# A two-layer decoder step on one NeuronCore: the prompt attention's compressed scores moved ahead, small operations once per unit, three weight sets, and the layer norm's tail moved into the decode passes

## The chip, the cores and the metric

One core of one Trainium2 chip runs the whole program in one launch. Its engines are TensorE (PE), VectorE (DVE), ScalarE (ACT), GpSimd (POOL) and SyncE (SP); each executes its own instructions in order, and they wait for each other through semaphores. The metric is the device time of one execution in microseconds. Before the change it is 2290.55 us, the median of three runs (2290.11 to 2293.26).

## What is computed

Two layers (`DEPTH = 2`), each over a prompt of 512 tokens and over 8 decode sequences of 8 new tokens with 2048 tokens of past. A layer is

```python
h = rms_norm(x, attn_norm)
q, gates, k_c, v_c, k_s, v_s, k_w, v_w, u = in_projection(h, ...)      # u: the GLU half of the conformer convolution
kcmp = rms_norm(compress_rows(k_c, ...), kc_norm); vcmp = compress_rows(v_c, ...)
o = gates[0] * softmax(q kcmp) vcmp + gates[1] * softmax(q k_s, chosen blocks) v_s + gates[2] * softmax(q k_w, window) v_w
c = silu(layer_norm(dwconv31(u) + b))
x = x + concat(o, c) @ w_out
x = x + conv_ffn(rms_norm(x, ffn_norm))
```

There are 8 query heads in 2 key heads (4 groups), head width 64. The prompt has 8 blocks of 64 keys and the model chooses up to 16 of them, so for the prompt "chosen blocks" is plain causal attention, and so is the window of 512. Compression makes 31 rows of the prompt's keys and 127 rows of the past of each decode sequence, with a small two-layer network with GELU. All data is float32.

## The kernel before

A layer runs through these stages, the same order on every engine: `glu` (GLU and the 31 taps of the convolution, the taps on VectorE), `project` (queries, keys, values, gates), `compress`, `prompt`, `decode`, `mix` (w_out), `expand` and `contract` (the feed-forward part). There is no planner. Each engine has its own list of calls, written out by hand, and the order on an engine is the order of that list.

**compress.** TensorE (`compress`, L633) turns the query and key heads, then makes the compressed rows of three jobs: the prompt (31 rows) and decode sequences 0 and 1 (127 rows each). A job's product with the first weights is `hidden(l, b, n)` (L629, n=0 for keys and 1 for values, 16 matmuls in 32 instructions), its GELU is VectorE's `gelu_in` (L1334 to L1338), ScalarE's `tanhed` and VectorE's `gelu_out` (L1344), its product with the second weights is `second` (L581). The keys are then normed (`key_means`, `key_norm`) and turned (`keys_T`, L601), and ScalarE copies them out of PSUM (`keys_kept`, `values_kept`, L920, the line of every plain copy). The last things before the prompt stage are `hidden(l, 1, 1)`, its GELU and `second` for sequence 1.

**prompt.** The prompt's attention is 16 units v = 4 g + t: g is one of 4 head groups, t one of 4 tiles of 128 queries. A unit handles two heads h (one per key head) and two branches e (chosen, window) over n = 128 (t+1) keys. Its steps before the change:

- TensorE `scores(v)`: 4 matmuls over n columns into PSUM banks 0 to 3 (L673) and one over 62 columns for the compressed keys into bank 4 (L674).
- VectorE `mask(v, h)` for each h: 31 compressed scores (L1406) and two times n scores (L1409), each added to its mask with the maximum kept, then a small operation (L1412), `masked`.
- ScalarE `exps(v, h)`: three exponentials with their sums (L1061).
- VectorE `weight(v, h)`: three small steps on three sums (L1419 to L1421), then three products (L1424), `p_ready`.
- TensorE `turn(v)`: 4 (t+1) transposes (L690) in groups of four into PSUM banks 6 and 7 by turns, and two for the compressed weights (L694). ScalarE copies each bank (L920), `pt_kept`.
- TensorE `weigh(v)`: products with the values (L708) and with the compressed values (L710) into bank 5. ScalarE `out_kept(v)` copies it to catT.

The loops stand so: TensorE does scores(v+1), weigh(v-1), turn(v); VectorE weight(v, 0), mask(v+1, 0), weight(v, 1), mask(v+1, 1); ScalarE out_kept(v-1), then for each h the copies of turn(v) and exps(v+1, h). There are two sets of weight buffers (PB) and of turned weights (PT). scores(v+1) waits until both heads of v are masked.

After unit 15 come the last steps of the conformer's layer norm and SiLU: for each of 4 channel tiles of 576 columns ScalarE's tanh (L1099), VectorE's scale (L1440) and multiply (L1441). Then VectorE copies the decode queries into QB, eight copies (L1452), and signals `qb_made`, for which TensorE's `decode` waits.

**decode.** Four passes p of two sequences each. TensorE: scores over the chosen pages (L746), the window (L752), the new keys and the compressed keys (L756, L759); then, in passes 0 to 2, the compression of the next two sequences (b2 and b2+1) between the steps of this one; transposes of the weights (L732); weighing (L794), `pv_done`; in passes 0 to 2 `sample_second(b2+1, 1)` (L581) and `keys_T` (L601); and last, behind `o_ready`, the transpose of the output (L808). VectorE's combination of the three branches (L1515 to L1517) waits for `pv_done` and signals `o_ready`. ScalarE's last calls of such a pass are `values_kept` and `keys_kept` for b2+1 and the copy of the output. Then the next pass begins.

SP issues loads in its own written order: in `compress` pages for decode sequences, the key pages and the window of pass 0 (`fetch_keys`, `fetch_window`); after `o_kept` 16 the new values of pass 0 (four reads of 4 KB, L324 and L325), and after `qb_made` the window of pass 1. POOL gathers the values of a pass after `o_kept` 16.

Of the kernel before, what the change touches and what calls it, by code (L numbers as in the profile page):

```python
# [11 lines left out]
ALU = mybir.AluOpType  # L12
# [4 lines left out]
P = 128  # L17
# [41 lines left out]
def host_tables():  # L59
# [14 lines left out]
    cmpm = np.zeros((P, 4, NCP), f)  # L74
    seen = np.ones((P, 4), f)
    for t in range(4):
        end = np.arange(NCP) * CHUNK + 31
        cmpm[:, t] = np.where(end[None, :] <= (t * P + q)[:, None], 0, NEG)
        seen[:, t] = (t * P + q) >= 31
# [18 lines left out]
BANKS = [3, 3, 5, 5]  # L98
# [47 lines left out]
def build(nc, I, O):  # L146
    ctx = ExitStack()
    with ctx:
        def sb(name, shape, dt=F32):
# [13 lines left out]
        cmpm = sb("cmpm", [P, 4 * NCP])  # L163
# [44 lines left out]
        thl = [rC[:, 4096 + 576 * i:4672 + 576 * i] for i in range(2)]  # L208
# [10 lines left out]
        PB = [[rA[:, 512 * i:512 * (i + 1)] for i in range(4)], [Z[:, i, 0:512] for i in range(4)]]  # L219
        PC = [rA[:, 2048 + 32 * i:2048 + 32 * i + NCP] for i in range(4)]  # L220
        PT = [[a.rearrange("p (k n) -> p k n", n=P) for a in b] for b in (
              [rA[:, 2176 + 512 * i:2688 + 512 * i] for i in range(4)] + [rA[:, 4224:4480]],
              [rB[:, 4096 + 512 * i:4608 + 512 * i] for i in range(3)] + [rC[:, 9976:10488], rC[:, 10488:10744]])]
# [31 lines left out]
                 "kct_made kct_kept kz_made vct_kept sc_made masked exped p_ready pt_made pt_kept o_made o_kept ks_in vs_in "  # L255
# [28 lines left out]
        def _(sp):  # L284
# [54 lines left out]
            for l in range(DEPTH):  # L339
# [27 lines left out]
                fetch_window(l, 0)  # L367
# [3 lines left out]
                fetch_cmp(l, 3)  # L371
                sp.wait_ge(*count("o_kept", 16))
# [126 lines left out]
        def _(pe):  # L499
# [133 lines left out]
            def compress(l):  # L633
# [22 lines left out]
                keys_T(NCP)  # L656
                hidden(l, 1, 1)
                sample_second(l, 1, 0, CG[0])
                sample_second(l, 1, 1, CG[0])
                pe.wait_ge(sh["vct_kept"], NJOB * l + 3)  # L660

            def prompt(l):

                def scores(v):
                    g, t = v // 4, v % 4
                    if v:
                        pe.wait_ge(*count("masked", 2))
# [3 lines left out]
                    for e in range(2):  # L671
                        for h in range(2):
                            mm(ps[:, 2 * e + h, 0:n], q[h], KT[hp[h], e, 0:n], start=True, stop=True)  # L673
                    mm(ps[:, 4, 0:2 * NCP], QT[:, g, t * P:(t + 1) * P], KcT[4][:, 0:2 * NCP], start=True, stop=True).then_inc(sh["sc_made"], 1)  # L674

                def next_bank():
                    seen_of["pt_kept"] += 1
                    if seen_of["pt_kept"] > 2:
                        pe.wait_ge(sh["pt_kept"], seen_of["pt_kept"] - 2)
                    return 6 + seen_of["pt_kept"] % 2  # L680

                def turn(v):
                    t, pb = v % 4, PB[v % 2]
                    for h in range(2):
                        pe.wait_ge(*count("p_ready"))
# [6 lines left out]
                    bank = next_bank()  # L692
                    for h in range(2):
                        ins = tr(ps[0:NCP, bank, h * P:(h + 1) * P], PC[2 * (v % 2) + h], ident[:, :])  # L694
                    ins.then_inc(sh["pt_made"], 1)

                def weigh(v):
                    t, pt = v % 4, PT[v % 2]
# [4 lines left out]
                    for e in range(2):  # L703
                        for k in range(t + 1):
                            j = e * (t + 1) + k
                            for h in range(2):
                                c = KVB + (3 + 2 * e) * P + HD * h
                                mm(out[h], Z[:, k, c:c + HD], pt[2 * h + j // 4][:, j % 4, :], start=j == 0, stop=False)  # L708
                    for h in range(2):
                        ins = mm(out[h], Vc[4][0:NCP, HD * h:HD * (h + 1)], pt[4][0:NCP, h, :], start=False, stop=True)  # L710
# [12 lines left out]
                pe.wait_ge(*count("masked", 2))  # L723
# [935 lines left out]
```

## Time and profile before

| | |
|---|---|
| median of 3 runs | 2290.55 us |
| profiled execution | 2291.77 us, span 2289.9 us |
| PE, PEld, DVE, ACT, POOL busy | 90%, 69%, 52%, 17%, 5% |
| mean granted TensorE clock | 0.940 |
| chain that ended last | PE 82%, DVE 9%, ACT 6%, all else 1% each or less |
| largest lines of the chain | L826 26%, L518 24%, L629 9%, L542 8%, L708 2%, L794 2% |
| HBM | 90 GB/s over the span |

PE stands for TensorE's matmuls and PEld for its weight loads, which overlap them. One float32 matmul is two PE instructions, a transpose is one. A row of instructions in order of time has start, length, engine, line, operation, what it writes and reads, and its form; `x8` means eight merged instructions; what stands in brackets is the idle time of the engine before it and what ended it. Instructions that follow each other on an engine overlap by a little, so the distance between their starts is shorter than their length.

### The profile page before, as it was taken

Reading aid. Unit: us, or ns where it says so; the run is one execution under the profiler, and the core shown is the slowest. Engines: PE = TensorE matmul, PEld = TensorE weight load, DVE = VectorE, ACT = ScalarE, POOL = GpSimd, SP = SyncE. Lnnn points to the kernel's source line nnn. Section 1 sums busy time; section 2 is a strip of 40 time slices with the busy share of each in tenths; the row PEclk is TensorE's granted clock in tenths of the full one; section 3 lists DMA queues with packets and bytes.
Section 4 is the critical chain, followed back from the end, with each engine's and each line's share of the span. In section 5 each row is a group of like instructions: output and inputs, shape, how many; then the busy total and the mean of one; then the engine's idle time right before and its main releaser. Section 6 shows DMA issues by size and latency. Waiting matters only on the chain.

```text
span 2289.9 us, 26753 instructions
## 1 busy us (share of the span) xinstructions
PE 2062.4 (90%) x9934; PEld 1577.3 (69%) x9934; DVE 1186.1 (52%) x3038; ACT 386.6 (17%) x1081; POOL 107.6 (5%) x206
## 2 busy tenths in 40 slices
PE   4999778898779999999989977878979799999999
PEld 3767645676657777777767666546757577777777
DVE  1898476444146666620039984664450467666000
ACT  1012166212110000000000122661220100000000
POOL 0001030000000000000000021100000000000000
PEclk8998688899889999999999986889989899999999
DMA  5202360465111222111222034005722022221122
GB/s 215 71 16 85 92 213 1 130 189 181 53 64 56 76 90 74 55 67 73 88 111 68 1 94 140 2 2 174 228 97 90 28 74 85 81 74 57 60 76 67
DMA packets 111173, 200.27 MB, mean 87 GB/s; under 512 B 14402, under 2 KB 82627, under 8 KB 105795
## 3 DMA queue, kind: packets, MB, share of 16 engines
q1 hardware_dynamic: 103618, 167.01, 21.9%
q0 software_dynamic: 5024, 29.01, 3.6%
q10 hardware_dynamic: 2400, 2.53, 0.3%
q8 instruction: 79, 1.29, 0.2%
q14 instruction: 52, 0.42, 0.1%
HBM read 190.81 MB, written 15.94 MB: 90 GB/s over the span
## 4 chain that ended last, share of the span: by engine, by line
PE 82%; DVE 9%; ACT 6%; issue 1%; DMA 1%; POOL 1%; ACTq 1%; DVEq 0%
PE ps L826 26%; PE ps L518 24%; PE ps L629 9%; PE ps L542 8%; PE ps L708 2%; PE ps L794 2%; PE ps L887 2%; PE ps L746 1%; ACT rA L1061 1%; ACT rC L1061 1%; PE ps L614 1%; PE ps L690 1%; PE ps L673 1%; ACT rB L920 1%; ACT rA L920 1%
## 5 line engine op out<-in xcount | busy, mean ns | idle before, releaser
L518 PE MATMUL ps<-rC,rB 128*128 128x288 f32 x1232 | 300.1, 406 | 0.0
L518 PEld LDWEIGHTS ps<-rC,rB 128*128 128x128 f32 x1232 | 234.1, 190 | 64.7
L1249 DVE SCALAR_TENSOR_TENSOR catT<-XC,par,catT 128x512 f32<-128x512 f32 x240 | 180.4, 752 | 8.3
L1607 DVE TENSOR_TENSOR xT<-xT,ps 128x576 f32<-128x576 f32 x16 | 12.1, 754 | 329.0 <-PE ps L518 294.0
L518 PE MATMUL ps<-rA,WR 128*128 128x288 f32 x512 | 128.5, 415 | 20.4 <-DVE rA L1221 20.4
L518 PEld LDWEIGHTS ps<-rA,WR 128*128 128x128 f32 x512 | 99.6, 195 | 49.2 <-issue 21.2
L826 PE MATMUL ps<-catT,rD 128*128 128x288 f32 x528 | 131.8, 406 | 0.3 <-DVE rD L1569 0.3
L826 PE MATMUL ps<-catT,XC 128*128 128x288 f32 x528 | 131.8, 406 | 0.3
L518 PE MATMUL ps<-catT,WR 128*128 128x288 f32 x512 | 130.0, 414 | 1.1 <-ACT catT L920 1.1
L826 PE MATMUL ps<-rA,rB 128*128 128x288 f32 x368 | 101.1, 419 | 28.8 <-DVE rA L1221 26.0
L629 PE MATMUL ps<-WR,rD 128*128 128x254 f32 x512 | 120.8, 394 | 0.0
L826 PEld LDWEIGHTS ps<-catT,XC 128*128 128x128 f32 x528 | 100.2, 190 | 29.4 <-issue 1.9
L826 PEld LDWEIGHTS ps<-catT,rD 128*128 128x128 f32 x528 | 100.2, 190 | 28.7 <-issue 1.2
L518 PEld LDWEIGHTS ps<-catT,WR 128*128 128x128 f32 x512 | 99.2, 194 | 29.4 <-ACT catT L920 1.5
L826 PE MATMUL ps<-rA,WR 128*128 128x288 f32 x448 | 117.8, 406 | 0.0
L629 PEld LDWEIGHTS ps<-WR,rD 128*128 128x128 f32 x512 | 99.8, 197 | 16.8 <-issue 0.3
L1160 ACT ACTIVATE rD<-rD 128x592 f32<-128x592 f32 x44 | 30.7, 697 | 465.7 <-DVE rD L1593 465.7
L826 PEld LDWEIGHTS ps<-rA,rB 128*128 128x128 f32 x368 | 71.8, 196 | 50.5 <-issue 26.9
L920 ACT ACTIVATE rC<-ps 128x326 f32<-128x326 f32 (+8 forms) x154 | 57.8, 399 | 260.1 <-PE ps L542 158.8
L826 PEld LDWEIGHTS ps<-rA,WR 128*128 128x128 f32 x448 | 85.1, 190 | 23.5
L542 PE MATMUL ps<-rB,rA 128*128 128x326 f32 (+1 forms) x320 | 89.8, 438 | 4.4 <-DVE XC L1232 4.4
L629 PE MATMUL ps<-rD 128*128 128x254 f32 x384 | 86.3, 380 | 0.0
(269 smaller groups left out, 3079.7 us busy)
## 6 DMA issues: line engine op xcount, KB each, us to landing
WR<-in_w_up SPq DMA_DIRECT2D x56, 512.0 KB, 3.7
rB<-in_w_down SPq DMA_DIRECT2D x16, 1408.0 KB, 6.1
WR<-in_kvc SPq DMA_DIRECT2D x128, 128.0 KB
rB<-in_ksT SPq DMA_DIRECT2D x256, 64.0 KB, 1.9
rB<-in_w_up SPq DMA_DIRECT2D x32, 512.0 KB, 4.4
rD<-in_kvc SPq DMA_DIRECT2D x96, 128.0 KB, 2.3
WR<-in_w_glu SPq DMA_DIRECT2D x16, 512.0 KB, 5.2
WR<-in_w_out SPq DMA_DIRECT2D x16, 512.0 KB, 3.6
```

The costliest lines, as they stand in the source:

```text
L518: ins = mm(ps[:, bank + hf, 0:HN], w[:, k * P:(k + 1) * P], rhs[:, k, hf * HN:(hf + 1) * HN], start=k == 0, stop=k == K - 1)
L542: ins = mm(ps[0:m, 4 * (t % 2) + ch, 0:CHW], hT[:, k, t * P:t * P + m], w[:, at * CHW:(at + 1) * CHW], start=k == 0, stop=k == KD - 1)
L614: ins = mm(ps[:, 4 + 3 * n, 0:2 * NCP].rearrange("p (h r) -> p h r", h=2), w1[n][:, j, :], xt[:, j % NPAIR, :, j // NPAIR:j // NPAIR + NCP ...
L629: ins = mm(ps[:, 4 + 3 * n, 0:2 * NCS].rearrange("p (c h) -> p c h", h=2), w1[n][:, j, :], rhs, start=j == 0, stop=j == 15)
L708: mm(out[h], Z[:, k, c:c + HD], pt[2 * h + j // 4][:, j % 4, :], start=j == 0, stop=False)
L794: ins = mm(ob[e][:, 0, col:col + P], PTS[j // 12][0:rows, j % 12, 64 * e:64 * (e + 1)], value(e), start=start, stop=stop)
L826: ins = mm(ps[:, bank, 0:HN], w[:, k, :], h[:, k, :], start=k == 0, stop=k == 3)
L887: ins = mm(ps[:, hf, 0:HN], WD[:, 0, f * P:(f + 1) * P], actT[:, f, hf * HN:(hf + 1) * HN], start=f == 0, stop=f == FT - 1)
L920: return act.activation(out, in_, ACT.Copy)
L1061: ins = act.activation(p, p, ACT.Exp, bias=st[:, c + 3 + e:c + 4 + e], scale=SCALE, accum_out=st[:, c + 6 + e:c + 7 + e])
L1160: act.activation(thf[f % 2][:, 0:FO_W], gcf[f % 2][:, 0:FO_W], ACT.Tanh, scale=0.5).then_inc(sh["ff_tanh"], 1)
L1249: stt(yc[:, 0:SEQ], xc[:, k:k + SEQ], w, yc[:, 0:SEQ], ALU.mult, ALU.add)
```

## The change

- **Compressed scores.** A new `cmp_scores` in TensorE's compress stage computes those of all 16 units at once into banks 0 and 1, and VectorE's `cmp_max` and `cmp_weight` and one ScalarE exponential over 1024 columns make the weights; `cmp_turned` turns them with 8 transposes into CT8. The units' L674, L694 and L1406 and the compressed exponential and product are gone. The mask table has 32 columns for a query tile, and the compressed values are made four times, in the four quarters of the partitions.
- **Once per unit.** `mask`, `exps`, `weight` and `turned_p` handle both heads in one call with one signal.
- **Three weight sets.** PB has three sets (the third in XC, where the window of decode pass 0 was loaded), PT one; turned weights go through three PSUM banks. TensorE runs scores(v+2), weigh(v-1), turn(v); ScalarE copies turn(v), then exps(v+2), then out_kept(v-1); VectorE mask(v+1), weight(v).
- **Norm's tail.** Channel tile p is done in decode pass p, its tanh on ScalarE before the wait for `ot_made`, its two VectorE steps before the wait for `pv_done`.
- **QB** is copied at the end of VectorE's compress stage. SP loads the window of pass 0 once 44 banks of the prompt stage are turned (unit 14).

```diff
-BANKS = [3, 3, 5, 5]
+BANKS = [2, 2, 4, 4]
...
                 fetch_keys(l, 0)
-                fetch_window(l, 0)
                 sp.wait_ge(*count("qk_done", 5))
                 fetch_cmp(l, 2)
                 sp.wait_ge(*count("hid_made", 4))
                 fetch_cmp(l, 3)
+                sp.wait_ge(sh["pt_made"], 48 * l + 44)
+                fetch_window(l, 0)
...
             def prompt_second(l, n):
                 pe.wait_ge(sh["vct_kept" if n else "kct_kept"], NJOB * l + 1)
-                second(n, NCP, ps[0:NCP, 2 if n else 6, 0:P], prompt_pick, CG[0])
+                if n == 0:
+                    second(0, NCP, ps[0:NCP, 6, 0:P], prompt_pick, CG[0])
+                    return
+                pe.wait_ge(*count("cmp_g"))
+                for i in range(4):
+                    for h in range(2):
+                        ins = mm(ps[32 * i:32 * i + NCP, 2, h * HD:(h + 1) * HD], prompt_pick(CG[0][1], h), w2[:, HD:P], start=True, stop=True)
+                ins.then_inc(sh["cmp_out"], 1)
+
+            def cmp_scores(l):
+                pe.wait_ge(sh["kct_kept"], NJOB * l + 2)
+                for t in range(4):
+                    for g in range(G):
+                        o = 256 * (t % 2) + 64 * g
+                        ins = mm(ps[:, t // 2, o:o + 64], QT[:, g, t * P:(t + 1) * P], KcT[4][:, 0:64], start=True, stop=True)
+                ins.then_inc(sh["cs_made"], 1)
+
+            def cmp_turned():
+                pe.wait_ge(*count("cs_ready"))
+                for t in range(4):
+                    for i in range(2):
+                        ins = tr(ps[:, (4, 7)[t // 2], (2 * (t % 2) + i) * P:(2 * (t % 2) + i + 1) * P],
+                                 CS[:, 256 * t + P * i:256 * t + P * (i + 1)], ident[:, :])
+                ins.then_inc(sh["ct_made"], 1)
...
                 prompt_second(l, 1)
                 keys_T(NCP)
+                cmp_scores(l)
                 hidden(l, 1, 1)
                 sample_second(l, 1, 0, CG[0])
                 sample_second(l, 1, 1, CG[0])
+                cmp_turned()
...
                 scores(0)
                 keys_T(NCS)
+                scores(1)
                 pe.wait_ge(sh["kct_kept"], NJOB * l + 3)
+                pe.wait_ge(*count("ct_kept", 2))
                 for v in range(16):
-                    if v < 15:
-                        scores(v + 1)
+                    if v < 14:
+                        scores(v + 2)
                     if v:
                         weigh(v - 1)
                     turn(v)
...
                 for v in range(16):
+                    turned_p(v)
+                    if v + 2 < 16:
+                        exps(v + 2)
                     if v:
                         out_kept(v - 1)
-                    for h in range(2):
-                        turned_p(v, h)
-                        if v < 15:
-                            exps(v + 1, h)
-                    bank_kept(PT[v % 2][4][0:NCP], NCP)
                 out_kept(15)
-                act.wait_ge(*count("kv_out", 16 * 12))
-                act.wait_ge(*count("gates_out", 16))
-                for c in range(CT):
-                    act.wait_ge(*count("ln_made"))
-                    if c >= 2:
-                        act.wait_ge(*count("conv_done"))
-                    act.activation(thl[c % 2], catT[:, CT + c, :], ACT.Tanh, scale=0.5).then_inc(sh["ln_tanh"], 1)
-                act.wait_ge(*count("conv_done", 2))
...
                         values_kept(NCS, Vc[b2 % 4 + 1], 3)
                         keys_kept(NCS, KcT[b2 % 4 + 1])
+                    if p == 0:
+                        act.wait_ge(*count("ln_made", 4))
+                    else:
+                        act.wait_ge(*count("conv_done"))
+                    act.activation(thl, catT[:, CT + p, :], ACT.Tanh, scale=0.5).then_inc(sh["ln_tanh"], 1)
                     act.wait_ge(*count("ot_made"))
...
+            def cmp_max():
+
+                dve.wait_ge(*count("cs_made"))
+                for i in range(2):
+                    ins = tt(CS[:, 512 * i:512 * (i + 1)].rearrange("p (t u c) -> p t u c", t=2, u=8),
+                             ps[:, i, :].rearrange("p (t u c) -> p t u c", t=2, u=8),
+                             cmpm[:, 64 * i:64 * (i + 1)].rearrange("p (t c) -> p t c", t=2).unsqueeze(2).to_broadcast([P, 2, 8, 32]), ALU.add)
+                step(ins)
+                cs = CS.rearrange("p (u c) -> p u c", c=32)
+                step(dve.tensor_reduce(cst[:, 0:32], cs, X, ALU.max))
+                tt(cs, cs, cst[:, 0:32].unsqueeze(2).to_broadcast([P, 32, 32]), ALU.subtract).then_inc(sh["cs_max"], 1)
+
+            def cmp_weight():
+
+                dve.wait_ge(*count("cs_exped"))
+                cs, r = CS.rearrange("p (u c) -> p u c", c=32), cst[:, 32:64]
+                step(dve.tensor_reduce(r, cs, X, ALU.add))
+                step(ts(r, r, 1e-30, None, ALU.max))
+                step(dve.reciprocal(r, r))
...
+                tt(cs, cs, r.unsqueeze(2).to_broadcast([P, 32, 32]), ALU.mult).then_inc(sh["cs_ready"], 1)
...
                 gelu_out(0, NCS, 0)
+                cmp_max()
                 next_in(l, 2, 1, NCS)
+                cmp_weight()
                 gelu_out(1, NCS, 0)
                 key_means(NCS)
...
+                mask(0)
+                key_norm(NCS)
+                for v in range(16):
+                    if v < 15:
+                        mask(v + 1)
+                    weight(v)
...
                         key_means(NCS)
                         key_norm(NCS)
+                    y = catT[:, CT + p, :]
+                    dve.wait_ge(*count("ln_tanh"))
+                    step(ts(thl, thl, 0.5, 0.5, ALU.mult, ALU.add))
+                    tt(y, y, thl, ALU.mult).then_inc(sh["conv_done"], 1)
                     dve.wait_ge(*count("pv_done"))
```

## Rows read from the trace of the kernel before

**Rows 1.** Table by stretches: busy of each engine, clock, DMA share, GB/s.

```profile
290.70:412.80 122.10, 96.36 (x737) 64.45 (x737) 78.33 (x418) 75.24 (x272) 18.73 (x32) 0.85 0.31 98
...
1425.40:1542.60 117.20, 93.02 (x722) 62.17 (x720) 74.95 (x396) 72.75 (x259) 11.45 (x21) 0.86 0.06 16
...
291.80:308.80 17.00, 13.29 (x51) 7.67 (x53) 11.55 (x70) 8.78 (x37) 12.86 (x22) 0.50 0.64 194
...
312.00:340.00 28.00, 21.43 (x194) 14.34 (x192) 20.69 (x113) 19.29 (x70) 1.57 (x3) 1.00 0.90 297
```

**Rows 2.** Waits of VectorE in layer 0's prompt stage: total, times, longest.

```profile
DVE rA L1406 <- PE ps L674: 14.2, 13, 2.4
...
DVE st L1419 <- ACT rA L1061: 12.3, 7, 3.9
```

**Rows 3.** Groups by form, 312 to 412.8 us: busy, mean ns.

```profile
L1061 ACT ACTIVATE rC<-rC,st 128x512 f32<-128x512 f32 x16 | 11.4, 718 | 0.0
...
L920 ACT ACTIVATE rB<-ps 128x512 f32<-128x512 f32 x18 | 10.4, 591 | 3.3 <-PE ps L690 3.0
...
L1409 DVE CUSTOM_DVE_ANT_0 rC<-ps,causal 128x512 f32<-128x512 f32 x15 | 9.8, 686 | 0.0
...
L1424 DVE TENSOR_SCALAR rC<-rC,st 128x512 f32<-128x512 f32 x16 | 7.0, 480 | 0.0
...
L1061 ACT ACTIVATE rA<-rA,st 128x31 f32<-128x31 f32 x26 | 8.2, 317 | 0.0
```

**Rows 4.** TensorE's instructions in order of time, 334 to 340 us.

```profile
334.91 1.99 PE L673 MATMUL ps<-rC 64*128 64x512 f32 x8 [0.39 <-DVE st L1412]
...
337.53 1.09 PE L708 MATMUL ps<-rB,rC 128*64 128x128 f32 x16 [0.27 <-ACT rC L920]
...
338.56 0.43 PE L710 MATMUL ps<-rC 31*64 31x128 f32 x4
...
338.92 0.88 PE L690 MATMUL ps<-ident,rA 128*128 128x128 f32 x6
```

**Rows 5.** In order of time: end of layer 0's compression stage; a long reduction.

```profile
278.23 8.83 PE L629 MATMUL ps<-WR,rD 128*128 128x254 f32 x32
...
289.11 0.42 DVE L1344 SCALAR_TENSOR_TENSOR rC<-rC 128x254 f32<-128x254 f32 x1 [0.22 <-ACT rC L1000]
...
440.78 1.09 DVE L1485 TENSOR_REDUCE impv<-rA 128x30 f32<-128x900 f32 x1
```

**Rows 6.** In order of time: from layer 0's prompt stage to its first decode matmul.

```profile
415.13 0.68 ACT L1099 ACTIVATE rC<-catT 128x576 f32<-128x576 f32 x1 [0.88 <-DVE catT L1441]
...
417.46 0.45 DVE L1440 TENSOR_SCALAR rC<-rC 128x576 f32<-128x576 f32 x1
...
417.94 0.76 DVE L1441 TENSOR_TENSOR catT<-catT,rC 128x576 f32<-128x576 f32 x1
...
418.62 1.01 DVE L1452 COPY QB<-rC 64x64 f32<-64x64 f32 x8
...
419.88 6.15 PE L746 MATMUL ps<-rB,QB 128*64 128x512 f32 x16 [7.11 <-DVE QB L1452]
```

**Rows 7.** In order of time: end of layer 0's decode pass 0.

```profile
467.47 0.35 DVE L1515 TENSOR_SCALAR rA<-ps,st 128x128 f32<-128x128 f32 x1 [2.73 <-PE ps L794]
...
467.88 0.28 PE L601 MATMUL ps<-ident,KN 127*128 127x127 f32 x1
...
468.08 0.44 ACT L920 ACTIVATE rC<-ps 127x128 f32<-127x128 f32 x2 [5.53 <-PE ps L581]
...
468.65 0.33 PE L808 MATMUL ps<-ident,rA 128*128 128x128 f32 x1 [0.49 <-DVE rA L1517]
```

**Rows 8.** TensorE around pass 3, layer 0; then two stretches of L518.

```profile
561.95 3.65 PE L746 MATMUL ps<-rB,QB 128*64 128x512 f32 x16
...
593.81 0.33 PE L808 MATMUL ps<-ident,rA 128*128 128x128 f32 x1 [1.30 <-DVE rA L1517]
...
594.67:604.40 9.73, 9.73 (x33) 7.42 (x34) 0.00 (x0) 0.00 (x0) 0.00 (x0) 0.82 0.28 117
...
604.40:612.20 7.80, 7.80 (x33) 6.10 (x33) 0.77 (x2) 0.68 (x1) 0.00 (x0) 1.00 0.20 67
```

More of the change, by code:

```diff
@@ L77, in host_tables @@
         end = np.arange(NCP) * CHUNK + 31
[L78 removed]
+        cmpm[:, t, 0:NCP] = np.where(end[None, :] <= (t * P + q)[:, None], 0, NEG)
         seen[:, t] = (t * P + q) >= 31
@@ L207, in build @@
         Vc = [rC[:, o + P * (5 + i):o + P * (6 + i)] for i in range(5)]
-        thl = [rC[:, 4096 + 576 * i:4672 + 576 * i] for i in range(2)]
+        thl = rA[:, 3856:4432]
         wrf = WR[:, :, :, :].rearrange("p s k n -> p (s k n)")
@@ L1041, in compress @@
                 keys_squared(NCP)
-                values_kept(NCP, Vc[4], 2)
+                act.wait_ge(*count("cmp_out"))
+                for i in range(4):
+                    ins = copy(Vc[4][32 * i:32 * i + NCP, :], ps[32 * i:32 * i + NCP, 2, 0:P])
+                ins.then_inc(sh["vct_kept"], 1)
                 tanhed(CG[0][0], NCS)
-                act.activation(KcT[4][:, 0:2 * NCP], ident[:, 0:2 * NCP], ACT.Copy, scale=0.0).then_inc(sh["kz_made"], 1)
+                act.activation(KcT[4][:, 0:64], ident[:, 0:64], ACT.Copy, scale=0.0).then_inc(sh["kz_made"], 1)
                 act.wait_ge(*count("kct_made"))
@@ L1454, in decode, with prompt, mask, weight @@
                 ins.then_inc(sh["qb_made"], 1)
+            def prompt(l):
+                def mask(v):
+                    t, c, pb = v % 4, 12 * (v % 3), PB[v % 3]
+                    dve.wait_ge(*count("sc_made"))
+                    if v >= 3:
+                        dve.wait_ge(*count("pt_made", BANKS[(v - 3) % 4]))
+                    n = (t + 1) * P
+                    for h in range(2):
+                        for e in range(2):
+                            ins = dve.tensor_tensor_reduce(pb[2 * h + e][:, 0:n], ps[:, 2 * e + h, 0:n], causal[:, SEQ - n:SEQ],
+                                                           1.0, -3.0e38, ALU.add, ALU.max, st[:, c + 2 * h + e:c + 2 * h + e + 1])
+                    step(ins)
+                    ts(st[:, c + 4:c + 8], st[:, c:c + 4], -SCALE, None, ALU.mult).then_inc(sh["masked"], 1)
+                def weight(v):
+                    g, t, c, pb = v // 4, v % 4, 12 * (v % 3), PB[v % 3]
+                    dve.wait_ge(*count("exped"))
+                    r = st[:, c + 8:c + 12]
+                    step(ts(r, r, 1e-30, None, ALU.max))
+                    step(dve.reciprocal(r, r))
+                    gate = Z[:, t, GB0:GB0 + 24].rearrange("p (h q r) -> p h q r", h=2, q=G)[:, :, g, 1:3]
+                    step(tt(r.rearrange("p (h e) -> p h e", h=2), r.rearrange("p (h e) -> p h e", h=2), gate, ALU.mult))
+                    n = (t + 1) * P
+                    for i in range(4):
+                        ins = ts(pb[i][:, 0:n], pb[i][:, 0:n], st[:, c + 8 + i:c + 9 + i], None, ALU.mult)
+                    ins.then_inc(sh["p_ready"], 1)
+                mask(0)
[4 more added lines that the diff above has]
+                    weight(v)
+                count("pt_made", BANKS[1] + BANKS[2] + BANKS[3])
+            def decode(l):
+                s = st
+                sc = S[:, 2576:2576 + NCS]
                 dve.wait_ge(*count("gates_in", 256))
```

133 lines of the change are left out of this document (48 added, 85 removed).

## The prediction

> **What bounds the kernel now.** I read the page's shares first: TensorE is busy for 90% of the span, and the chain that ended last is 82% TensorE. That says where the time is, but not what this change is worth, since it works on one stage of each layer and its two borders. So I went to the table by stretches [rows 1]. The reader is to see three things in it. The prompt stage takes 122.1 us in layer 0 and 117.2 in layer 1, and in it TensorE's matmuls cover only 96 us and 93 us, VectorE 78 and ScalarE 75 of them: no engine is full, three take turns. Right behind it are 7.11 us in which TensorE does nothing [rows 6]. And the granted clock of the prompt stage is a mean of 0.85, a mixture of its two levels, 2.4 and 1.2 GHz.
>
> The waits of the prompt stage come next [rows 2]. VectorE stands 14.2 us before masking (L1406) for the last score matmul, and 12.3 us at L1419, the first step of a weight, for an exponential. So the unit's loop is serial: scores of the next unit, mask of head half 0, weight and mask of head half 1, masked, scores again, with a wait for an exponential that ScalarE reaches only behind its copies.
>
> **The prompt stage, 64 + 64 small steps less.** Durations are those of the largest unit (t=3, 512 keys) [rows 3, 4]; the smaller ones follow by columns. Scores: 8 instructions over 512 columns take 1.99 us, of which about 0.27 is the tail after the last one, so 1.71 of TensorE's time, and 0.43, 0.85, 1.28 for t=0 to 2. Turning: six 128-column transposes end after 0.88, which is 0.10 each and 0.43, 0.85, 1.28, 1.7 for the 4, 8, 12, 16 of a unit. Weighing: 16 instructions in 1.03 us (337.53 to 338.56), so 0.5, 1.0, 1.5, 2.0, and 0.36 for the compressed part, which stays. With 0.2 at each of three changes of kind the four units of a group cost TensorE 4.27 + 4.27 + 5.0 + 1.44 + 2.4 = 17.4 us. A group now takes 122.1/4 = 30.5 and 117.2/4 = 29.3 us.
>
> VectorE after the change, for t=3: four masks at 0.61 from start to start (0.686 less the 0.07 that neighbours overlap) and some 0.2 for the small step, 2.6 us; weights four times 0.40 and three small steps of 0.2, 2.2 us. The change removes the 31-column mask and weight and half of the small steps of every unit. ScalarE: four exponentials at 0.71 and four copies at 0.5 to 0.6, 5.1 us in the largest unit with the output copy. Both stay below TensorE over a group (about 14.5 and 15 us), and since the exponentials run two units ahead, the wait at L1419 goes. What is late next is the order on TensorE: scores(v+2) wait for masked(v+1), and scores, weighing and turning stand in one line behind that. Per unit the longer of TensorE's line and VectorE's (weight or scores, then mask): after v=t0 4.6 (TensorE), t1 4.8 (VectorE: scores 2.2 incl. handover, then the 2.6 mask), t2 3.7, t3 5.0, together 18.1 us. Three PSUM banks for four turned banks, and ScalarE being late at one of them, I put at 0.9 a group: 19 us, 76 a layer. Filling the line (first scores, two masks) and emptying it (last copies, last weighing) cost about 4 more, and the part at 1.2 GHz, where TensorE's line is twice as long (17 us at the start of the stage stand at 0.50 [rows 1]), another 4. So 84 us in layer 0 and 80 in layer 1: **-38 and -37**. Bounds: TensorE's own work without any wait, 4 x 17.4 + 3 = 73 (-49), and on the other side a loop with today's waits that only loses its small operations: on the path of a unit stand two 31-column masks and one weight at 0.1 to 0.15 from start to start, a short exponential at 0.3 [rows 3], the pair of compressed score matmuls at 0.4 and some 0.6 of small steps, 1.6 x 16 = 25 us, which leaves 97 (-25). I stay near the first, since a third weight set and the exponentials ahead take two of the three edges out of the loop.
>
> **The compression stage gets work [rows 5].** (a) hidden(1,1) starts at 278.23 as soon as the keys are turned. Now prompt_second has 12 more instructions (0.9 us), the scores wait for the copy of the keys (0.7), and 16 instructions with full weight loads follow (0.1 each at 2.4 GHz, 0.2 at 1.2): 3.2 us. (b) On VectorE the sum over 1024 columns, three small steps and the product over 1024 stand between gelu_in and gelu_out (L1344, 289.11), on which the stage's last matmuls wait. The reduction of 900 columns took 1.09, so 1.25 twice and 0.6: 3.1 us, all exposed, as TensorE is idle there. The larger half, cmp_max, lies beside the 8.8 us of hidden(1,1) and costs nothing; without that cover it would be 3.9. (c) Eight transposes before the first scores, 0.9 to 1.8: 1.3. Sum **+7.5 a layer**, bounds +5 and +9.
>
> **The border to decoding [rows 6].** The first decode matmul (L746) waits 7.11 us in front for QB, behind four tanh, scale and multiply steps and eight copies. All of that leaves: what stays is the copy of the last output, 0.45. **-6.65 a layer.** The matmuls that follow ran at 1.2 GHz, 16 in 6.15 us, where they take 3.65 in another pass [rows 8]: -2.5 if the clock stays up over a 0.45 pause, which I take at seven in ten: **-1.7**. Late next would be the window of pass 0, whose load SP now issues behind unit 14's transposes (1 MB, some 9 us ahead of its use) and the four small reads that SP issues after the last output copy, due 3.7 us later. I give it 0, up to +2. The values gathered by POOL have more than 30 us. QB's copies move beside TensorE's last compression work.
>
> **The norm's tail in the passes speaks against the change [rows 7].** In passes 0 to 2, ScalarE's tanh stands behind keys_kept of the second sequence, and that copy waits for a transpose which TensorE does after the weighing. VectorE's two steps stand before its wait for pv_done. Now VectorE starts L1515 at 467.47, at once behind the weighing, and TensorE turns the output at 468.65, 1.18 later. After: ScalarE's copies end at 468.52; tanh 0.68 and handover 0.1; scale and multiply 1.17 from start to end of their slot (L1440 at 417.46, its multiply at 417.94, the next at 418.62); then the same 1.18. That is 471.65, **3.0 later**, and TensorE has nothing else queued behind. In pass 3 there are no keys and the tail lies beside the weighing. Six pass ends (three a layer): **+18.1**. They now hold about 3.7 us without work of weight.
>
> The clock: at the end of pass 3 TensorE has a gap of 1.30 and one transpose (593.81) before work begins again at 594.67, and the next 9.73 us stand at a mean clock of 0.82, against 7.80 at 1.00 for the same 33 instructions [rows 8]. So 1.9 us were lost there, while today's ends of passes 0 to 2, with 0.49, lose nothing. For the new gaps of 3.7 I take 1.2 each, bounds 0 and 1.9: **+7**. The Trainium skill (TensorE: Matmul & The Clock Gate, Why this matters for your kernels) warns that an idle gap between bursts sends the array back to half rate; by that rule every one of the six ends would pay, and without it the sum would be 7 us lower. [...]
>
> **Sum.** Compression 2 x 7.5 = +15; prompt -38 - 37 = -75; border 2 x (-6.65 - 1.7) = -16.8; pass ends +18.1 + 7 = +25.1. Together -51.7. The profiled execution took 2291.77 (span 2289.9), 1.2 over the median of 2290.55, so 2240.1 by it and **2239** as a median.
>
> **Rivals.** All but the terms named are as in the sum, whose terms outside the prompt stage are +15 - 16.8 + 25.1 = +23.3.
> (A) TensorE's line runs without any wait and the gaps leave the clock alone: 122.1 to 73 and 117.2 to 73 in the prompt stages, -93, and 7 less at the ends: -77, **2214**. For it: the exponentials two units ahead leave only masked to wait for. Against: score banks have a single set, so a mask of 2.6 and its scores can't overlap.
> (B) The exchange goes on: the loop masked, scores, mask still sets the pace with today's waits and only the small operations go, -25 a layer: -50 + 23.3 = -27, **2264**. For it: VectorE's 14.2 us of waits are on just this edge. Against: weight(v) now lies beside scores(v+2).
> (C) The pass ends don't pay, because the tanh gets done beside the weighing: 25 off the sum, **2214**. For it: TensorE weighs for 5 us there, with ScalarE nearly idle. Against: ScalarE executes in order, and the copy ahead of the tanh needs a transpose that comes later.
> (D) Slower: the prompt stage falls to 1.2 GHz as a whole. TensorE's 15 us of array work a group become 30, with the changes of kind about 31, no less than a group takes now. Nothing is won there, the border's 3.4 for the clock neither: +23.3 + 3.4 = +27, **2318**. It decides from the point at which the stage gains less than the 11.7 us a layer that the rest costs, so above 110 us in layer 0. For it: the first 17 us stand at 0.50 today, after a pause that now grows by 3. Against: TensorE's work fills over 80% of the shorter stage, and the stretch 312 to 340, where it does 77%, is at 1.00 [rows 1].
>
> **Chances.** Forecast 0.52, A 0.13, B 0.20, C 0.10, D 0.05. The range holds the forecast, A, C and B with some 5 us on either side: 2207 to 2268; D is outside, and so is what A and C give together or B with dearer pass ends. Within 0.2% (4.6 us, about what can be told from no change) 0.03, faster 0.92, slower 0.05.
>
> **What would show it.** The prompt stage should measure 84 us and TensorE's transposes should hardly wait for VectorE; no wait at L746 for QB; at the first three pass ends of a layer the output transpose should come some 4.2 us behind L794's last matmul, with VectorE's multiply and ScalarE's tanh between; between gelu_in and gelu_out of the last job 3.1 us of VectorE. I am wrong if a unit's masks wait longer than its scores last, if the prompt stage stays above 95, or if the pass ends look as they do today.

## The result: 0.5% slower, and the profile after

The changed kernel took 2302.88 us (median of 5, 2302.79 to 2304.56) against 2291.05 us for the kernel before in the same session. The ratio is 1.0047, 95% interval 1.0034 to 1.0060: slower by 12 us where 52 us less were forecast, outside the range of 2207 to 2268.

The table by stretches of the changed kernel has a stretch and its length, then the busy time of TensorE (PE), its weight loads, VectorE, ScalarE and GpSimd, then the granted clock, DMA share and GB/s. Its rows are the prompt stage and the decode stage of layer 0, then the prompt stage of layer 1.

```profile
301.60:415.10 113.50, 81.68 (x674) 57.41 (x673) 58.05 (x258) 61.04 (x194) 16.52 (x30) 0.84 0.33 105
...
415.54:603.70 188.16, 158.24 (x1047) 123.42 (x1047) 83.63 (x240) 38.73 (x98) 12.16 (x14) 0.92 0.47 153
...
1440.70:1549.40 108.70, 76.24 (x674) 53.87 (x673) 58.13 (x258) 60.76 (x194) 15.43 (x27) 0.90 0.11 33
```

The same table of the kernel before follows for its decode stage of layer 0, which [rows 1] lacks, and for layer 1's prompt stage. The second line corrects [rows 1]: layer 1's prompt stage begins with the scores of unit 0 at 1419.91. At 1425.40, where I had put its start, the scores of the second unit were already running. So the stage is 122.7 us long and not 117.2.

```profile
419.88:594.67 174.79, 153.10 (x1046) 120.34 (x1046) 79.08 (x232) 36.37 (x94) 10.15 (x12) 0.95 0.49 158
...
1419.91:1542.60 122.69, 96.59 (x737) 64.95 (x737) 78.09 (x418) 75.28 (x272) 16.94 (x29) 0.84 0.10 29
```

The work did go: against [rows 1] VectorE's busy time in layer 0's prompt stage fell from 78.3 to 58.1 us and ScalarE's from 75.2 to 61.0, TensorE's from 96.4 to 81.7. Yet the stage is only 8.6 us shorter. The budget by stage is given in us against the kernel before. The compression stage is counted from the turning of the heads, for which TensorE waits (at 243.56 us after the change and 244.04 before, in layer 0), the others from the first score matmul, the last weighing and the first decode matmul, up to the first matmul of `mix`:

| | forecast a layer | layer 0 | layer 1 |
|---|---|---|---|
| compression stage | +7.5 | +11.4 | +11.7 |
| prompt stage | -38, -37 | -8.6 | -14.0 |
| pause before the first decode matmul | -6.65 | -6.7 | -6.7 |
| decode stage (clock at its start, pass ends) | +10.9 | +13.4 | +12.7 |

The columns of the layers add up to +13.2; the spans differ by 12.9 (2302.8 against 2289.9), most of the rest being the 0.5 us by which layer 0's compression stage starts earlier.

The waits tell what took the place of the old ones. In the prompt stage of layer 0 after the change (total, times, longest):

```profile
PE ps L731 <- ACT catT L946: 26.2, 15, 3.8
PE ps L700 <- DVE st L1474: 3.9, 3, 1.9
...
DVE rA L1471 <- PE ps L700: 15.9, 5, 4.9
```

L731 is the weighing (L708 before), L946 ScalarE's plain copy, and the copy that writes catT is `out_kept`. Before, the weighing never waited for it (L708 has only waits for turned weights). Now every weighing but the first does, 1.75 us in the mean, and VectorE, whose masks stand behind the scores that stand behind the weighing, waits 39.1 us in that stage (three rows of 15.9, 11.8 and 11.4) where it waited 14.2 for scores [rows 2]. The wait at the first step of a weight, 12.3 there and 5.1 in the other set of buffers, is 4.3 over all three sets, as forecast. In order of time, from the weighing of unit 4 to that of unit 5:

```profile
343.73 0.66 PE L731 MATMUL ps<-rA,rC 128*64 128x128 f32 x8 [1.24 <-ACT catT L946]
...
345.37 1.08 ACT L946 ACTIVATE rA<-ps 128x512 f32<-128x512 f32 x2 [1.79 <-PE ps L717]
...
346.34 0.72 ACT L1095 ACTIVATE rC<-rC,st 128x512 f32<-128x512 f32 x1
...
348.46 0.71 ACT L1095 ACTIVATE rC<-rC,st 128x512 f32<-128x512 f32 x1
...
349.17 0.26 ACT L946 ACTIVATE catT<-ps 128x128 f32<-128x128 f32 x1
...
349.57 1.98 PE L731 MATMUL ps<-rA,rC 128*64 128x128 f32 x16 [3.15 <-ACT catT L946]
...
352.10 2.82 PE L717 MATMUL ps<-ident,rA 128*128 128x128 f32 x12
```

The reader is to see a ring. A weighing starts at 343.73, and its output is ready some 1.0 us later. ScalarE, in its written order, first waits for the transposes of unit 5 behind that weighing and copies them (345.37), then does the four exponentials of unit 7, two ahead (346.34 to 349.17), and only then copies the output of unit 4. PSUM bank 5, into which all weighings go, is free at 349.43, and the next one starts at 349.57. The transposes of unit 6 (352.10) and the scores of unit 9 follow behind it. In this ring every step is serial: weighing, transposes, copies, exponentials, output copy. The waits also cost clock: the weighing at 349.57, behind an idle time of 3.15, ran at a granted clock of 0.50 and took 1.98 us for 16 instructions, which take 1.09 in the first row of the next profile.

### The profile page after: what moved, and what is told of

It is laid out like the page before. It is cut to its first block, busy times and chain, and to the rows that moved or that the text cites. A ratio compares the mean times of both kernels' runs of the same rounds, so it can differ in the third digit from the quotient of the medians.

```text
span 2302.8 us, 26213 instructions
## 1 busy us (share of the span) xinstructions
PE 2053.4 (89%) x9910; PEld 1578.9 (69%) x9910; DVE 1158.8 (50%) x2736; ACT 361.0 (16%) x933; POOL 106.2 (5%) x206
## 4 chain that ended last, share of the span: by engine, by line
PE 81%; DVE 9%; ACT 6%; issue 2%; DMA 1%; POOL 1%; ACTq 1%; DVEq 0%
PE ps L852 26%; PE ps L520 24%; PE ps L654 9%; PE ps L544 8%; PE ps L731 2%; PE ps L913 2%; PE ps L772 2%; ACT rA L946 2%; PE ps L820 1%; PE ps L639 1%; PE ps L717 1%; ACT rA L1095 1%; DMA pgi<-in_chunk_pages 1%; PE ps L511 1%; PE ps L700 1%
## 5 line engine op out<-in xcount | busy, mean ns | idle before, releaser
L852 PEld LDWEIGHTS ps<-rA,WR 128*128 128x128 f32 x448 | 85.1, 190 | 23.5
L731 PE MATMUL ps<-rA,rC 128*64 128x128 f32 x640 | 46.0, 293 | 52.6 <-ACT catT L946 52.6
L946 ACT ACTIVATE rC<-ps 128x326 f32<-128x326 f32 (+8 forms) x136 | 49.2, 386 | 266.3 <-PE ps L544 158.8
```

Source lines behind the costliest of these rows:

```text
L731: mm(out[h], Z[:, k, c:c + HD], PT[2 * h + j // 4][:, j % 4, :], start=j == 0, stop=False)
L852: ins = mm(ps[:, bank, 0:HN], w[:, k, :], h[:, k, :], start=k == 0, stop=k == 3)
L946: return act.activation(out, in_, ACT.Copy)
```

## The experiments

Ratios are to the kernel before, run in turns on the same chip; the brackets hold 95% intervals. Differences in us between two changed kernels set medians of different sessions side by side, in which the kernel before took 2291.1 to 2294.3 us, so they are good to about 3 us. "Prompt stage" is from here on the time from the first score matmul to the first decode matmul in layer 0: 129.2 us before, 113.9 after the change.

### The output copy first

```diff
                 for v in range(16):
+                    if v:
+                        out_kept(v - 1)
                     turned_p(v)
                     if v + 2 < 16:
                         exps(v + 2)
-                    if v:
-                        out_kept(v - 1)
```

> The changed kernel with one thing moved: ScalarE's out_kept(v-1) stands ahead of the copies of turn(v) and of exps(v+2), as in the kernel before, instead of behind them. Theory O (output copy): weigh(v) writes bank 5, which has one set, and waits for the copy of output v-1; that copy stands on ScalarE behind the copies of unit v and the exponentials of v+2, so the loop of the prompt stage is weigh, turn, four copies, four exponentials, output copy, all in series (26.1 us a group). TensorE's 1.75 us mean wait for catT goes, and the prompt stages fall from 113.5 and 108.7 us to 84 to 92: 2245 to 2260 in all, against 2303 of the changed kernel. Theory S (score banks): the loop masked, scores, mask sets the pace; the prompt stages stay above 105, 2295 or more.

Measured: 2251.1 us, 0.9816 (0.9799 to 0.9832). The prompt stage fell to 85.1 us in layer 0 and from 109.1 to 83.3 in layer 1. One call moved ahead of two others is worth 52 us, and theory O holds. The rows around the same units, the weighings of units 5 and 6:

```profile
340.21 1.09 PE L731 MATMUL ps<-rA,rC 128*64 128x128 f32 x16
...
341.60 1.31 PE L717 MATMUL ps<-ident,rA 128*128 128x128 f32 x10
...
342.38 0.26 ACT L946 ACTIVATE catT<-ps 128x128 f32<-128x128 f32 x1
...
344.60 1.53 PE L731 MATMUL ps<-rA,rC 128*64 128x128 f32 x24
```

The weighings are 4.4 us apart with scores and transposes between, and none of them waits: the output of the first is copied at 342.38, 2.2 us before bank 5 is written again. TensorE's two largest remaining waits in the stage are those that the forecast had named, `masked` and ScalarE's copies of turned weights:

```profile
PE ps L700 <- DVE st L1474: 5.6, 5, 1.9
PE ps L731 <- ACT rA L946: 2.1, 3, 0.8
```

### The norm's tail at the start of a pass

```diff
                 for p in range(NPR):
...
+                    if p == 0:
+                        act.wait_ge(*count("ln_made", 4))
+                    else:
+                        act.wait_ge(*count("conv_done"))
+                    act.activation(thl, catT[:, CT + p, :], ACT.Tanh, scale=0.5).then_inc(sh["ln_tanh"], 1)
                     act.wait_ge(*count("cmp_max"))
...
                     ts(sc, sc, s[:, 3:4], None, ALU.mult).then_inc(sh["pc_ready"], 1)
+                    y = catT[:, CT + p, :]
+                    dve.wait_ge(*count("ln_tanh"))
+                    step(ts(thl, thl, 0.5, 0.5, ALU.mult, ALU.add))
+                    tt(y, y, thl, ALU.mult).then_inc(sh["conv_done"], 1)
```

(and the same calls taken out of their places at the end of the pass)

> The changed kernel with the norm's tail moved inside a decode pass: ScalarE's tanh first in the pass, VectorE's two steps behind pc_ready, where it idles for 4.6 us. If the pass ends pay for standing behind keys_kept, as forecast: the wait before L834 returns from 3.3 to 0.5 us in passes 0 to 2, the decode stages fall from 188.2 and 187.5 us by 8.4 and by 3 to 5 more because the clock no longer falls behind the gap: 2279 to 2284. If the longer decode stage came from the clock at the border or from the window's late load, nothing changes: 2303.

Measured: 2276.8 us, 0.9914 (0.9895 to 0.9933), 26 us under the changed kernel, a little more than forecast. The decode stage of layer 0 is 174.6 us against 188.2, that of layer 1 173.0 against 187.5. In the changed kernel the end of pass 0 reads, beside [rows 7]:

```profile
461.24 0.45 ACT L946 ACTIVATE rC<-ps 127x128 f32<-127x128 f32 x2 [5.54 <-PE ps L583]
...
461.56 0.68 ACT L1163 ACTIVATE rA<-catT 128x576 f32<-128x576 f32 x1
...
462.28 0.46 DVE L1562 TENSOR_SCALAR rA<-rA 128x576 f32<-128x576 f32 x1 [4.39 <-ACT rA L1163]
...
464.63 0.33 PE L834 MATMUL ps<-ident,rA 128*128 128x128 f32 x1 [3.31 <-DVE rA L1567]
464.88 5.35 PE L772 MATMUL ps<-rB,QB 128*64 128x512 f32 x16
```

The last row is what the gap costs a second time: the 16 matmuls of the next pass take 5.35 us, where they take 3.65 behind a gap of 0.5 [rows 8]. The summary of what L834 waits for (total, times) has its weight loads and matmuls together for all eight passes of the two layers; in the changed kernel first, with the tail moved second:

```profile
  DVE rA L1567: 46.3, 16
```

```profile
  DVE rA L1567: 8.0, 8
```

### Both

The two edits together.

> Both of the edits of the two runs before: output copy first, and the norm's tail at the start of a pass. If the two are independent: the sum of their gains, 2222 to 2240. If the prompt stage's gain was held back by something that the pass ends also hold, less than the sum.

Measured: 2220.1 us, 0.9672 (0.9654 to 0.9690). That is 83 us under the changed kernel, against 52 + 26 = 78 for the two alone, so they are independent to within some 5 us. Prompt stage and decode stage of layer 0:

```profile
303.00:386.30 83.30, 71.24 (x676) 49.52 (x675) 57.91 (x258) 62.10 (x196) 16.80 (x30) 0.94 0.44 142
386.30:558.50 172.20, 150.51 (x1047) 119.81 (x1047) 83.61 (x240) 38.93 (x98) 12.19 (x14) 0.96 0.53 168
```

Both clocks are higher than in the changed kernel (0.84 and 0.92): less idle time comes back a second time as clock.

### The same position in the kernel before

```diff
                 for v in range(16):
-                    if v:
-                        out_kept(v - 1)
                     for h in range(2):
                         turned_p(v, h)
                         if v < 15:
                             exps(v + 1, h)
                     bank_kept(PT[v % 2][4][0:NCP], NCP)
+                    if v:
+                        out_kept(v - 1)
```

> The kernel before with out_kept(v-1) moved behind both heads' copies and exponentials of the same turn of the loop. Theory O: the position alone costs time, but less than in the changed kernel, since scores(v+2) and the output copy then become ready at about the same time (exponentials 1.7, copies 0.4 and 0.3 against scores 2.4): +3 to +25 us, 2294 to 2316. Theory S: no change, 2291.

Measured: 2304.8 us, 1.0049 (1.0032 to 1.0066), +11 us. The wait appears here too, where the kernel before has none:

```profile
PE ps L708 <- ACT catT L920: 11.1, 14, 2.1
```

It is less than half of the 26.2 us after the change. The reason forecast, that here the scores of the next unit become free at about the same time, fits this, but no run tests it. So the position costs 11 us by itself and about 50 together with the rest of the change.

### The compressed weights off the border

On top of "both": `cmp_weight` behind `mask(0)` and `key_norm`, `cmp_turned` behind `scores(1)`, and ScalarE's two copies of it behind `keys_kept`.

```diff
                 next_in(l, 2, 1, NCS)
-                cmp_weight()
                 gelu_out(1, NCS, 0)
...
                 mask(0)
                 key_norm(NCS)
+                cmp_weight()
...
                 scores(1)
+                cmp_turned()
```

> e3 with VectorE's cmp_weight moved from between gelu_in and gelu_out of the last job to behind mask(0), and TensorE's eight transposes with ScalarE's two copies behind scores(1). If those 3.1 us of VectorE and 1.9 us of transposes are exposed in front of the prompt stage, as the trace of the changed kernel has it (TensorE idle 5.1 us before its last second()): TensorE's wait there falls to about 2, the prompt stage starts 5 us earlier and gets 2 to 4 of it back at its start: -2 to -7 us in both layers together against e3, 2213 to 2218. If the start of the prompt stage is held by VectorE anyway: no change, 2220.

Measured: 2214.0 us, 0.9652 (0.9636 to 0.9669), 6 us under "both" and the lowest median of the study. But the interval overlaps that of "both" (0.9654 to 0.9690), so a gain isn't shown. The first scores come at 298.3 instead of 303.0 us; 2.0 of these 4.7 arise before the compression stage, which the edit doesn't touch, and the prompt stage gives back 3.6 in layer 0 (86.9 against 83.3). Compression and prompt stage together are 1.0 us longer in layer 0 and 3.1 shorter in layer 1 than in "both"; the rest of the 7.5 by which the two spans differ lies elsewhere. What the edit does show is that the sum and product were exposed: TensorE's wait before the last `second` fell from 5.1 to

```profile
297.26 0.66 PE L583 MATMUL ps<-par,rC 128*127 128x64 f32 x4 [2.22 <-DVE rC L1373]
```

### One unit of lead instead of two

On top of "both"; `scores(1)` and `exps(1)` ahead of the loops are taken out with it.

```diff
                 for v in range(16):
-                    if v < 14:
-                        scores(v + 2)
+                    if v < 15:
+                        scores(v + 1)
...
                     turned_p(v)
-                    if v + 2 < 16:
-                        exps(v + 2)
+                    if v + 1 < 16:
+                        exps(v + 1)
```

> e3 with one unit of lead instead of two: TensorE scores(v+1), weigh(v-1), turn(v), ScalarE exps(v+1) behind the copies of unit v. All else, the merged small operations too, stays. If the third weight set is what took the exponentials out of the loop: the loop is exponentials, weight, turn, copies, by t some 4.6, 5.6, 6.8 and 7.9 us, 25 us a group instead of 20, so +15 to +20 us a layer against e3, 2250 to 2260. If the merged operations and the hoisted scores brought the gain and the lead is idle: 2220 to 2225.

Measured: 2328.9 us, 1.0149 (1.0132 to 1.0166), 109 us over "both". The direction was right and the size far off: the prompt stage is 136.5 us, not 100 (25 a group). The rows name what the forecast lacked:

```profile
364.76 1.23 PE L700 MATMUL ps<-rC 64*128 64x128 f32 x8
...
366.03 0.29 DVE L1469 CUSTOM_DVE_ANT_0 XC<-ps,causal 128x128 f32<-128x128 f32 x1 [3.29 <-PE ps L700]
...
368.72 1.67 DVE L1485 TENSOR_SCALAR rC<-rC,st 128x512 f32<-128x512 f32 x4
...
370.45 3.27 PE L717 MATMUL ps<-ident,rC 128*128 128x128 f32 x16 [1.88 <-DVE rC L1485]
...
375.15 0.42 DVE L1469 CUSTOM_DVE_ANT_0 rA<-ps,causal 128x256 f32<-128x256 f32 x1 [4.76 <-PE ps L700]
```

VectorE's weight(v) stands behind mask(v+1), which waits for scores that TensorE issues behind the transposes of unit v-1, and turn(v) waits for weight(v). Masks (L1469) wait 62 us in layer 0's prompt stage, weights (L1479) 8. With one unit of lead that order closes a second ring. In the first unit shown the mask was done in time and the exponentials came last; in the next one, at 375.15, the mask did. The run doesn't separate lead from order, so a second one does.

### One unit of lead, weight first

```diff
                 for v in range(16):
+                    weight(v)
                     if v < 15:
                         mask(v + 1)
-                    weight(v)
```

> e6 with VectorE's order turned: weight(v), then mask(v+1). In the trace of e6 weight(v) stands behind mask(v+1), which waits for scores(v+1), and TensorE's turn(v) behind weight(v): a loop of scores, mask, weight and turn. If that order is what made e6 30 us slower a layer than forecast, the stage becomes 96 to 104 us a layer (exponentials, weight, turn and copies in the loop, 25 us a group): 2250 to 2270. If one unit of lead alone costs as much as in e6: 2310 to 2330.

Measured: 2286.2 us, 0.9969 (0.9958 to 0.9980), 43 us under the run before and 66 over "both". Order was two fifths of the 109 us, lead is three fifths. The prompt stage is 113.5 us in layer 0, 28.4 a group where the forecast had 25, so it was too low by 16 us or more in all. The ring is the one that it named, exponentials, weight, turn and copies, as the rows from one weight to the next show:

```profile
351.49 1.68 DVE L1485 TENSOR_SCALAR rC<-rC,st 128x512 f32<-128x512 f32 x4
...
353.22 2.00 PE L717 MATMUL ps<-ident,rC 128*128 128x128 f32 x16 [2.75 <-DVE rC L1485]
...
353.91 2.06 ACT L945 ACTIVATE rA<-ps 128x512 f32<-128x512 f32 x4 [2.91 <-PE ps L717]
...
354.04 0.17 DVE L1472 TENSOR_SCALAR st<-st 128x4 f32<-128x4 f32 x1
...
355.84 0.42 ACT L1094 ACTIVATE XC<-XC,st 128x128 f32<-128x128 f32 x1
...
357.52 0.17 DVE L1479 TENSOR_SCALAR st<-st 128x4 f32<-128x4 f32 x1 [3.31 <-ACT XC L1094]
```

The next unit is masked at 354.21, but its exponentials start only at 355.84, behind ScalarE's copies of the turned weights. ScalarE waits 30.1 us for transposes in this stage and 4.5 for masks, and VectorE, in the stretch 310 to 400, for the exponentials:

```profile
DVE st L1479 <- ACT rC L1094: 13.6, 5, 3.8
DVE st L1479 <- ACT XC L1094: 13.6, 5, 3.3
DVE st L1479 <- ACT rA L1094: 12.5, 4, 4.8
```

These 39.7 us are the kernel before's 12.3 of [rows 2] and 5.1 in its other set, grown. It had the two heads of a unit as separate steps, so that VectorE could work on one while ScalarE had the other; that this is what kept its wait short is my reading and not tested alone. Without the lead, the merged steps and the rest of the change, with both repairs, come out only 0.3% under the kernel before.

### The compressed scores twice

On top of "both", with the 16 matmuls of `cmp_scores` issued twice a layer.

```diff
-                for t in range(4):
+                for t in range(8):
+                    t = t % 4
                     for g in range(G):
```

> e3 with the 16 matmuls of cmp_scores done twice into the same place, which changes no value: the cost of cmp_scores by itself, 32 instructions more a layer. In the changed kernel they took 7.09 us in layer 0 and 5.03 in layer 1, at a clock between its two levels. If this time is all on the path: +3.4 (2.4 GHz) to +7 (1.2 GHz) a layer, 2227 to 2234. If it is partly hidden behind what waits in the stage: less than +3 in both.

Measured: 2234.6 us, 0.9739 (0.9722 to 0.9755): +14.6 us, 7.3 a layer for 32 instructions, at the upper end. That is what the instructions themselves take, so all of it is on the path: the 64 take 13.91 us in layer 0 at a granted clock of 0.50, and 11.89 in layer 1. In the changed kernel the 32 read, and further on the wait before the last `second`,

```profile
278.14 7.09 PE L608 MATMUL ps<-rC 128*128 128x64 f32 x32 [0.48 <-ACT rC L946]
...
298.92 1.08 PE L583 MATMUL ps<-par,rC 128*127 128x64 f32 x4 [5.14 <-DVE rC L1373]
```

### The tail alone on the kernel before

`thl` in rA as after the change, the tanh behind `keys_kept` and the two VectorE steps before `pv_done`, as in the change; nothing else of it.

> The kernel before with one part of the change alone, the norm's tail in the decode passes, placed as in the change; QB's copies stay at the start of decode. By the traces so far: the pause in front of the first decode matmul falls from 7.1 to about 1.8 us, a layer's three pass ends pay 2.8 each and the clock behind them 3 to 5 together: -5.3, -1 to -2, +8.4, +3 to +5, so +3 to +8 a layer, 2297 to 2306. If the pass ends of the changed kernel were longer for another reason than the tail (the window's or the values' load): -5 to -7 a layer, 2278 to 2281.

Measured: 2304.5 us, 1.0052 (1.0038 to 1.0066), +11 us or 5.5 a layer. In layer 0 the stretch from the first score to the first decode matmul is 5.5 us shorter and the decode stage 12.5 longer (187.3 against 174.8). TensorE's wait at a pass end in layer 0 is 3.3 us, as in the changed kernel:

```profile
PE ps L808 <- DVE rA L1513: 9.9, 3, 3.3
```

So this one part, alone, loses more at the six pass ends than it wins at the two borders.

## Why the prediction was wrong

**The step that failed** is the prompt stage's "What is late next is the order on TensorE: scores(v+2) wait for masked(v+1), and scores, weighing and turning stand in one line behind that". The output copy was in the sum, but only as ScalarE's 0.3 us ("5.1 us in the largest unit with the output copy"). That weigh(v) waits for `o_kept` of v-1, and that this copy had moved from the front of ScalarE's loop to its end, behind the exponentials of a unit two ahead, is nowhere in the sum. "ScalarE being late at one of them, I put at 0.9 a group" is the term that stood where the ring should. Its true size can be worked out from the same rows as the forecast: ScalarE's 15 us a group, TensorE's weighing 5.0 + 1.4 and about 0.7 a unit to the first turned bank, 24 us and a dozen handovers, an estimate. Measured, two groups took 52.2 us between the weighings at 349.57 and 401.75, 26.1 each, where 19 were forecast.

**With the copy first the rest of that step comes out, in part by luck.** The stage from first score to first decode matmul takes 85.1 us in layer 0, forecast 84 + 0.45; in layer 1 83.3, forecast 80.5 from a stage that I had measured too short. Two groups take 35.2 us there between the weighings at 340.21 and 375.36, 17.6 each where 19 were forecast, so 70.4 of the 85.1 are groups at full pace, and filling, emptying and the part at 1.2 GHz cost about 15 where 8 were forecast. The two misses cancel. TensorE's largest wait is the one for masked(v+1), as forecast, 5.6 us, and the clock's mean is 0.90.

**Compression: mechanism right, a count and a clock wrong.** +11.4 and +11.7 instead of +7.5. I took `cmp_scores` for 16 instructions at 0.1 us, 1.6 us. It has 4 x 4 matmuls and each is two instructions, so 32. They took 7.09 us in layer 0, at a granted clock of 0.50 throughout, which alone accounts for more than the miss; in layer 1, at a mean of 0.74, 5.03. So about 1.6 us of the excess are the count and the rest is the clock. The 12 further instructions of `prompt_second`, put at 0.9 us, cost next to nothing: its 16 take 0.45 us, where the 4 before took 0.41. VectorE's part was as forecast: product and sums from 295.12 to 298.4, 3.2 us, and TensorE's wait rose from 2.22 to 5.14; nothing of its longer half, `cmp_max`, is on the path. The eight transposes took 1.8 where 1.3 were forecast.

**Border: right.** The pause fell from 7.1 to 0.42 us, the 16 matmuls behind it took 3.65 in both layers instead of 6.15 and 6.13, so -2.5 where I had put in -1.7 for a chance of seven in ten. The window's load, issued at 407.11, wasn't waited for.

**Pass ends: right, and a little dearer.** TensorE's wait is 3.31 against 0.49, +2.8 for a forecast of 3.0. The clock is the term that was too small. Behind the three gaps of layer 0 the 16 matmuls took 5.35 us each instead of 3.65, 1.7 a gap, and in layer 1 6.46, 5.92 and 5.35, 2.3 in the mean, where I took 1.2 with an upper bound of 1.9: 11.9 in all where 7 were forecast. With 8.4 of waits, and the 2.5 that its start gained, this makes up layer 1's +12.7. In layer 0 another 2.2 us lie in pass 3, where the first 48 weighing instructions took 5.01 us in the changed kernel, and 2.84 before the change and in layer 1 of the same execution. They aren't owed to the pass ends: with the tail at the start of a pass they take 4.97. Pass 3 has no new gap either; TensorE waits 11.37 us for VectorE's and ScalarE's work in it in both kernels, and before the change the clock was up again behind it by the time of the weighing. Why it rose later here stays open.

**Of the rivals** none was this. (D) had the right sign and the point of decision held in the mean (less than 11.7 gained a layer, 11.3 measured): with what the terms measured it lies at about 11.4 - 6.7 + 13.4 = 18 us in layer 0, and the stages gained 8.6 and 14. But its mechanism, a stage at 1.2 GHz as a whole, is refuted by a mean clock of 0.84 and 0.90. I looked for rivals among waits that the trace of before shows. This one has no row there, because the copy's position was safe. Of the signs named in advance two came true: VectorE's masks waited for scores, 39.1 us, and the prompt stage stayed above 95.

## What to carry to other kernels

For every buffer with a single set, ask in the new order who frees it and what stands in front of that call on its engine. Merged or earlier work on an in-order engine delays the smallest call behind it, and here 0.26 us of copy behind 2.8 us of exponentials was worth 52 us, as much as the whole forecast gain. A step moved "into idle time" belongs where its engine is idle before the stage's last release, not at its end: moving the same tail from the end of a pass to its start gave 26 us. And merged steps need a longer lead: with one unit of it instead of two they gained next to nothing here.

## What the runs showed of the hardware

- A float32 matmul instruction with 128 columns of weights and 64 moving columns took 0.22 us at a granted clock of 0.50 (32 in 7.09 us), nearly twice as long as a weighing instruction with 64 columns of weights and 128 moving columns at the same clock (16 in 1.98 us, 0.12 each). So here the time went with the weights and not with the moving side; TensorE's weight loads were busy for the whole stretch.
- The 32 took 5.03 us in layer 1, where the mean clock was 0.74, and 32 more, in the run with the scores twice, cost 7.3 a layer.
- A gap of 3.3 us at a pass end was followed by 16 matmuls in 5.35 to 6.46 instead of 3.65 us, and closing such gaps gave more than the gaps: 8.4 us of waits a layer, 13.6 us of stage in layer 0.
